# Two of the memory's key units issued in parts among the one-column products of the recurrent samples

## The chip, the cores and the metric

One NeuronCore of a Trainium2 chip runs the whole program. The metric is the device time of one execution in microseconds (us), lower is better. TensorE is called PE here, VectorE DVE, ScalarE ACT, GpSimd POOL, and SP is the engine whose queue issues the DMAs. "PEclk" is the clock that TensorE was granted: 1.00 is its upper level of 2.4 GHz, 0.50 its lower one of 1.2 GHz.

## The reference, cut to what matters

The program is one step of a two-layer decoder trunk for a prompt of 512 tokens and 8 samples of one token each, D = 1024. The change lies in layer 0, in the even mixer, whose two head groups update recurrent states, and it moves pieces of the memory's keys of the same layer:

```python
# even mixer, GLA heads (4 of 64 x 128): per sample  S = diag(f) S + k v^T ;  o = q S
o_gla, s_gla = gla_recurrence(q, k, v, log_f, s_gla)
# even mixer, RWKV-7 heads (8 of 64 x 64): per sample  S = S diag(w) + (S (-kk)) (kk*a)^T + v k^T ;  y = S r
y, s_rwkv = rwkv_recurrence(r4, decay, k4, v4, kk, a, s_rwkv)
# memory keys, needed by the cross attention that follows the mixer
kv = rmsnorm(mem, mem_norm) @ w_xkv          # (256, 1024) @ (1024, 2048)
k  = rmsnorm(kv[..., :D_MODEL], xk_norm)
```

## The kernel before, in words

Engines run their own instruction lists and wait for each other by semaphores. The program is a row of stages (`with self.stage()`); within a stage each engine's instructions stand in the order in which they were written by hand, and an engine starts a stage when the instructions that `self.ends(...)` and `self.after(...)` name are done. So the order on PE around the change is fixed by the code, not by a planner.

The key half of the memory's product is cut into 8 units of 128 output columns (`KeysAhead`). One unit is 8 matmuls of 128 x 128 weights (the raw weights in `w`) against 256 memory tokens, accumulated in one PSUM bank. These units are not the mixer's own work: they are issued ahead of time, at places of the mixer where PE would otherwise wait. Each needs its weights loaded by SP (`load`), the product on PE (`product`, matmuls on line 304), a copy to SBUF by ACT (`kept`, line 313) and a store by SP (`store`). Three weight buffers turn: unit u+3 is loaded when unit u is done. `product` takes a range of its 8 matmuls, waits for its weights when the range holds the first, and signals `ahead_done` when it holds the last:

```python
def product(self, pe, u, bank, parts=range(KT)):
    ...
    if parts[0] == 0:
        pe.wait_ge(*self.at(k.ahead_loaded[x], 16 * (u // self.RAW + 1)))
    for t in parts:
        ins = k.nc.tensor.matmul(k.ps[:, bank, 0:MEM], self.raw[x][:, t], self.rows[:, t], start=t == 0, stop=t == KT - 1)
    if parts[-1] == KT - 1:
        ins.then_inc(k.ahead_done.sem, 1)
```

Two places matter.

- **GLA samples**, the end of `gla_states`. POOL updates the 8 sample states (line 1479). PE meanwhile issues units 0 and 1 (bank 6 and 7), then waits for POOL, then reads the updated states with 32 one-column matmuls (line 1540): the state of one sample is the weight (64 rows x 128 columns), the query of that token the one moving column. ACT copies units 0 and 1 (line 313, twice) and then the samples' outputs (line 1435, twice). The next stage, `rwkv_low_rank`, opens on PE with unit 2, which waits for those last ACT copies, and goes on with the decay and gate products (line 1640).
- **RWKV samples**, the end of `rwkv_sample`. DVE finishes the new states in several steps (lines 1842 to 1849). PE issues the norm sums (line 1788), unit 7 (bank 6), waits for DVE's last step, then reads the states with 64 one-column matmuls of 64 x 64 weights (line 1799). ACT copies unit 7 and then the outputs (line 1825, twice). The next stage, `unit_inverses`, opens with transposing products on PE (line 2067) and memsets on POOL (line 1896).

The matmuls are float32, and each stands in the trace as two records (and two of the weight load on PEld).

Of the kernel before, what the change touches and what calls it, by code (L numbers as in the profile page):

```python
# [334 lines left out]
class Kernel:  # L335
# [1036 lines left out]
    def gla_states(self):  # L1372
# [18 lines left out]
        with self.stage() as block:  # L1391
# [89 lines left out]
            @block.tensor  # L1481
            def _(pe):
                self.after(pe, dve=1)
                for t in range(NC):
                    for h in range(4):
                        ins = nc.tensor.transpose(self.ps[:, (0, 1, 6, 7)[t], h * P:(h + 1) * P],
                                                  c[:, GV + h, t * P:(t + 1) * P], self.const("ident"))
                ins.then_inc(self.tensor_out2.sem, 1)
                self.tensor_out2.count += 1
                for h in range(4):  # L1490
                    ins = nc.tensor.transpose(self.ps[0:B, 4, h * P:(h + 1) * P], c[:, GV + h, T:N], self.const("ident"))
                ins.then_inc(self.tensor_out.sem, 1)
                self.ahead.sums(pe, 5)
                pe.wait_ge(self.vector_out.sem, self.vector_out.at(2))
                for t in range(NC):
                    for j in range(2):
                        ins = nc.tensor.transpose(self.ps[:, 2 + t // 2, (t % 2) * 256 + j * P:(t % 2) * 256 + (j + 1) * P],
                                                  ke[:, j, t * P:(t + 1) * P], self.const("ident"))
                ins.then_inc(self.tensor_out.sem, 1)
                pe.wait_ge(self.scalar_out.sem, self.scalar_out.at(5))  # L1500
                for t in range(NC):
                    for h in range(4):
                        rows = slice(64 * (h % 2), 64 * (h % 2) + 64)
                        at = (t % 2) * 256 + (h // 2) * P
                        ins = nc.tensor.matmul(self.ps[rows, 2 + t // 2, at:at + P],
                                               kt[:, t, (h // 2) * P + rows.start:(h // 2) * P + rows.stop],
                                               vt[:, t, h], start=True, stop=True)
                ins.then_inc(self.tensor_out.sem, 1)
                pe.wait_ge(self.scalar_out.sem, self.scalar_out.at(4))
                for b0 in range(B):  # L1510
                    for par in range(2):
                        ins = nc.tensor.matmul(self.ps[64 * par:64 * par + 64, 4 + b0 // 2, (b0 % 2) * 256:(b0 % 2) * 256 + 256],
                                               self.cst[0:B, SEL_AT + b0 * P:SEL_AT + b0 * P + 64],
                                               vs[0:B, par:4:2, :], start=True, stop=True)
                ins.then_inc(self.tensor_out.sem, 1)
                pe.wait_ge(self.vector_out.sem, self.vector_out.at(3))
                pe.wait_ge(self.vector_out2.sem, self.vector_out2.at(1))
                for h in range(4):
                    for t in range(NC):
                        cols = slice(t * P, (t + 1) * P)  # L1520
                        nc.tensor.matmul(self.ps[:, h, cols], vt[:, t, h], pt[:, 2 * (h % 2) + h // 2, cols], start=t == 0,
                                         stop=False, skip_group_check=True)
                for hp in range(2):
                    for t in range(1, NC):
                        cols = slice(t * P, (t + 1) * P)
                        for par in range(2):
                            rows = slice(64 * par, 64 * par + 64)
                            ins = nc.tensor.matmul(self.ps[:, 2 * hp + par, cols], st[rows, t - 1, hp * P:(hp + 1) * P],
                                                   qe[rows, hp, cols], start=False, stop=t == NC - 1, skip_group_check=True)
                ins.then_inc(self.tensor_out.sem, 1)  # L1530
                pe.wait_ge(self.vector_out.sem, self.vector_out.at(7))
                for u in range(2):
                    self.ahead.product(pe, u, 6 + u)
                pe.wait_ge(self.pool_out.sem, self.pool_out.at(3))
                for j in range(2):
                    for b0 in range(B):
                        at = j * B + b0
                        for par in range(2):
                            rows = slice(64 * par, 64 * par + 64)
                            ins = nc.tensor.matmul(self.ps[:, 4 + par, at:at + 1], ss[rows, b0, j],  # L1540
                                                   c[rows, GQ + j, T + b0:T + b0 + 1], start=True, stop=True)
                ins.then_inc(self.tensor_out.sem, 1)
                self.tensor_out.count += 6
# [190 lines left out]
    def rwkv_sample(self, following):  # L1734
# [14 lines left out]
        with self.stage() as block:  # L1749
# [8 lines left out]
            @block.tensor  # L1758
            def _(pe):
                self.after(pe, dve=1)  # L1760
                for j in range(4):
                    ins = nc.tensor.transpose(self.ps[0:B, 4, j * P:(j + 1) * P], c[:, RV + j, T:N], self.const("ident"))
                ins.then_inc(self.tensor_out.sem, 1)
                self.ahead.product(pe, 6, 6)
                pe.wait_ge(self.vector_out.sem, self.vector_out.at(1))
                flat = pr.rearrange("p b j i -> p (b j i)")
                for n in range(4):
                    ins = nc.tensor.matmul(self.ps[:, n, :], self.const("head_ones"), flat[:, n * 512:(n + 1) * 512],
                                           start=True, stop=True)
                ins.then_inc(self.tensor_out.sem, 1)  # L1770
                pe.wait_ge(self.scalar_out.sem, self.scalar_out.at(2))
                for j in range(4):
                    ins = nc.tensor.matmul(self.ps[:, 7, j * B:(j + 1) * B], self.const("ones"), sq[:, j, T:N], start=True, stop=True)
                ins.then_inc(self.tensor_out2.sem, 1)
                vh = vs[0:B].rearrange("p j (q i) -> p j q i", q=2)
                for b0 in range(B):
                    if b0 == 4:
                        pe.wait_ge(self.ahead_kept.sem, self.ahead_kept.at(7))
                    if b0 == 6:
                        pe.wait_ge(self.scalar_out2.sem, self.scalar_out2.at(1))  # L1780
                    for par in range(2):
                        ins = nc.tensor.matmul(self.ps[64 * par:64 * par + 64, 4 + b0 // 2, (b0 % 2) * 256:(b0 % 2) * 256 + 256],
                                               self.cst[0:B, SEL_AT + b0 * P:SEL_AT + b0 * P + 64], vh[:, :, par, :],
                                               start=True, stop=True)
                ins.then_inc(self.tensor_out.sem, 1)
                pe.wait_ge(self.vector_out.sem, self.vector_out.at(2))
                for j in range(4):
                    ins = nc.tensor.matmul(self.ps[:, j, :], self.const("ones"), sq[:, j, 0:T], start=True, stop=True)
                    if j % 2:
                        ins.then_inc(self.tensor_out2.sem, 1)  # L1790
                pe.wait_ge(self.vector_out.sem, self.vector_out.at(4))
                self.ahead.product(pe, 7, 6)
                pe.wait_ge(self.vector_out.sem, self.vector_out.at(5))
                for j in range(4):
                    for b0 in range(B):
                        at = j * B + b0
                        for par in range(2):
                            rows = slice(64 * par, 64 * par + 64)
                            ins = nc.tensor.matmul(self.ps[rows, 4 + par, at:at + 1], ss[rows, b0, j], c[rows, RR + j, T + b0:T + b0 + 1],
                                                   start=True, stop=True)  # L1800
                ins.then_inc(self.tensor_out.sem, 1)
                self.tensor_out.count += 4
                self.tensor_out2.count += 3
# [2038 lines left out]
```

## Time and profile before

| what | value |
|---|---|
| time, median of 3 runs | 2054.99 us |
| the three runs | 2050.84, 2054.99, 2059.64 us |
| profiled execution, its own time | 2050.99 us |
| its span, first to last instruction | 2049.0 us |
| mean granted TensorE clock | 0.978 |
| PE busy | 1953.4 us (95% of the span) |
| share of PE in the chain that ended last | 83% |

The profiled execution has 1.99 us outside its span, and stands 4.0 us below the median of the three runs, which lie 8.8 us apart (0.43%).

### The profile page before, as it was taken

The page shows a single profiled execution, that of the slowest core. Times are in us where ns is not written, and L with a number is a line of the kernel's source. Part 1 is how long each engine was busy: PE and PEld are TensorE (multiplying, and loading weights), DVE is VectorE, ACT ScalarE, POOL GpSimd, SP SyncE. Part 2 cuts the span into 40 slices and gives each one's busy share as a digit, 9 for nine tenths or more (in the row PEclk, how much of TensorE's full clock was granted, in tenths as well). Part 3 has the DMA queues.
Part 4 walks back from the last instruction along what each step waited for, and adds up shares of the span by engine and source line. Part 5 has one row for each costly group of instructions (what it writes and reads, how often), then busy time and mean ns, then how long its engine had stood idle before and what let it go on. Part 6 is the DMA issues. An engine that isn't in the chain of part 4 may idle for free.

```text
span 2049.0 us, 39390 instructions
## 1 busy us (share of the span) xinstructions
PE 1953.4 (95%) x17453; PEld 1823.5 (89%) x17453; DVE 1181.3 (58%) x1476; ACT 488.0 (24%) x820; POOL 229.0 (11%) x215
## 2 busy tenths in 40 slices
PE   8999889989999999999999988888899999999999
PEld 8998768878969999999999975587888699999999
DVE  6885675477546555554467447554864565555532
ACT  2322543242232111110022045444322321111000
POOL 1210131022102000001110011031321010000000
PEclk9999998999999999999999999889999999999999
DMA  5222320025452222232222232302355422222321
GB/s 211 83 83 76 101 76 3 2 105 191 155 232 91 93 92 92 92 109 87 82 86 93 82 127 90 125 15 88 141 188 207 184 93 93 92 91 96 101 98 56
DMA packets 55278, 215.38 MB, mean 105 GB/s; under 512 B 6770, under 2 KB 9458, under 8 KB 48626
## 3 DMA queue, kind: packets, MB, share of 16 engines
q1 hardware_dynamic: 55154, 213.59, 30.4%
q8 instruction: 94, 1.54, 0.3%
q14 instruction: 30, 0.25, 0.0%
HBM read 198.07 MB, written 15.50 MB: 104 GB/s over the span
## 4 chain that ended last, share of the span: by engine, by line
PE 83%; DVE 9%; ACT 3%; issue 2%; DMA 1%; POOL 1%; SPq 0%; DVEq 0%; ACTq 0%; POOLq 0%
PE ps L602 62%; PE ps L304 2%; PE ps L889 2%; PE ps L2495 1%; PE ps L1935 1%; PE ps L1928 1%; DVE w_lo L575 1%; PE ps L1325 1%; PE ps L2884 1%; DMA h<-in_mem_k 1%; DVE mx_lo L675 1%; PE ps L2466 1%; DVE w_hi L573 1%; POOL spare L982 1%; PE ps L2132 1%
## 5 line engine op out<-in xcount | busy, mean ns | idle before, releaser
L602 PE MATMUL ps<-mx_hi,w_hi 128*128 128x260 f32 x2560 | 519.1, 284 | 8.5 <-DVE w_lo L575 7.5
L602 PE MATMUL ps<-mx_hi,w_lo 128*128 128x260 f32 x2560 | 516.4, 283 | 0.0
L602 PE MATMUL ps<-mx_lo,w_hi 128*128 128x260 f32 x2560 | 515.9, 283 | 0.0
L602 PEld LDWEIGHTS ps<-mx_hi,w_hi 128*128 128x128 f32 x2560 | 396.2, 189 | 10.7 <-DVE w_lo L575 7.5
L602 PEld LDWEIGHTS ps<-mx_hi,w_lo 128*128 128x128 f32 x2560 | 395.6, 189 | 0.0
L602 PEld LDWEIGHTS ps<-mx_lo,w_hi 128*128 128x128 f32 x2560 | 394.6, 189 | 0.0
L573 DVE CAST w_hi<-w 128x1024 fp32r<-128x1024 f32 (+1 forms) x240 | 181.9, 758 | 284.2 <-PE ps L602 274.5
L575 DVE TENSOR_TENSOR w_lo<-w,w_hi 128x1024 fp32r<-128x1024 f32 (+1 forms) x240 | 310.4, 1294 | 8.2
L602 PE MATMUL ps<-hid_hi,w_hi 128*128 128x260 f32 x704 | 141.8, 283 | 0.0
L602 PE MATMUL ps<-hid_hi,w_lo 128*128 128x260 f32 x704 | 141.7, 283 | 0.0
L602 PE MATMUL ps<-hid_lo,w_hi 128*128 128x260 f32 x704 | 141.3, 282 | 0.0
L706 DVE TENSOR_TENSOR spare<-ps,rstd 128x520 f32<-128x520 f32 x88 | 61.3, 696 | 136.6 <-PE ps L602 136.0
L681 POOL TENSOR_TENSOR spare<-spare,spare 128x520 f32<-128x520 f32 x35 | 67.1, 1918 | 534.0 <-ACT spare L669 533.8
L714 DVE TENSOR_TENSOR x<-x,ps 128x520 f32<-128x520 f32 x48 | 33.4, 696 | 136.9 <-PE ps L602 136.9
L602 PEld LDWEIGHTS ps<-hid_lo,w_hi 128*128 128x128 f32 x704 | 108.6, 188 | 0.0
L602 PEld LDWEIGHTS ps<-hid_hi,w_hi 128*128 128x128 f32 x704 | 108.4, 188 | 0.0
L602 PEld LDWEIGHTS ps<-hid_hi,w_lo 128*128 128x128 f32 x704 | 108.4, 188 | 0.0
L602 PE MATMUL ps<-src_hi,w_hi 128*128 128x260 f32 x464 | 95.7, 285 | 3.3 <-ACT src_hi L1181 3.3
L602 PE MATMUL ps<-src_lo,w_hi 128*128 128x260 f32 x464 | 95.5, 285 | 0.0
L602 PE MATMUL ps<-src_hi,w_lo 128*128 128x260 f32 x464 | 95.1, 284 | 0.0
L663 ACT ACTIVATE mx_hi<-x,par 128x520 fp32r<-128x520 f32 x48 | 34.8, 732 | 244.3 <-DVE x L714 240.2
L1122 ACT ACTIVATE spare<-spare 128x520 f32<-128x520 f32 x44 | 28.2, 641 | 268.4 <-DVE spare L706 268.4
(517 smaller groups left out, 2641.2 us busy)
## 6 DMA issues: line engine op xcount, KB each, us to landing
w<-in_w_gu SPq DMA_DIRECT2D x88, 512.0 KB, 3.6
w<-in_w_in SPq DMA_DIRECT2D x56, 512.0 KB, 3.7
w<-in_w_down SPq DMA_DIRECT2D x32, 704.0 KB, 4.0
w<-in_w_xkv SPq DMA_DIRECT2D x32, 512.0 KB, 3.7
scr<-in_mem_k SPq DMA_DIRECT2D x10, 1024.0 KB, 7.6
scr<-in_mem_v SPq DMA_DIRECT2D x10, 1024.0 KB, 19.8
w<-in_w_out SPq DMA_DIRECT2D x16, 512.0 KB, 6.8
w<-in_w_xq SPq DMA_DIRECT2D x16, 512.0 KB, 4.5
```

Of the source, the lines that this page charges most:

```text
L304: ins = k.nc.tensor.matmul(k.ps[:, bank, 0:MEM], self.raw[x][:, t], self.rows[:, t], start=t == 0, stop=t == KT - 1)
L573: nc.vector.tensor_copy(hi, raw).then_inc(self.weights_hi.sem, 1)
L575: nc.vector.tensor_tensor(lo, raw, hi.bitcast(F32), ALU.subtract).then_inc(self.weights_split.sem, 1)
L602: ins = nc.tensor.matmul(self.ps[:, 2 * (o % 2) + s, 0:b - a], w[:, k, :], v[:, x, a:b], start=first, stop=last)
L663: self.nc.scalar.activation(self.mx[0][:, o], self.x[:, o], ACT.Copy, scale=gain[:, o:o + 1]).then_inc(self.x_hi.sem, 1)
L675: self.nc.vector.scalar_tensor_tensor(self.mx[1][:, o], self.x[:, o], gain[:, o:o + 1], self.mx[0][:, o].bitcast(F32), ALU.mult, ALU.subtr ...
L681: eng.tensor_tensor(self.acc, self.sq[0] if o == 1 else self.acc, self.sq[o % 3], ALU.add).then_inc(self.x_summed.sem, 1)
L706: self.nc.vector.tensor_tensor(out, self.pair(2 * (o % 2)), self.rstd[:].rearrange("p (s n) -> p s n", s=2), ALU.mult).then_inc(self.produ ...
L714: self.nc.vector.tensor_tensor(x, x, self.pair(2 * (o % 2)), ALU.add).then_inc(self.product_read[o % 2].sem, 1)
L889: ins = nc.tensor.matmul(self.ps[:, 2 * (u // 4) + m, :], mem[:, x, lo_m:hi_m], w[:, k, :], start=x == 0 and n == 0, stop=x == KT - 1 and ...
L982: nc.gpsimd.tensor_tensor(self.mem_acc, self.mem_sq[:, 0] if k == 1 else self.mem_acc, self.mem_sq[:, k], ALU.add).then_inc(self.mem_summe ...
L1122: nc.scalar.activation(gate, gate, ACT.Silu).then_inc(self.silu_done.sem, 1)
```

## The change

At the GLA samples unit 1 is cut: its first two matmuls stay ahead of the wait for POOL, and its other six are issued one by one among the one-column products, ahead of the pairs 1, 4, 7, 10, 13 and 15 of 16. At the RWKV samples unit 7 is cut in the same way: two matmuls stay ahead of the wait for DVE, and six are issued ahead of the pairs 2, 7, 12, 17, 22 and 27 of 32. No instruction is added or removed, and no other engine's list changes.

```diff
                 pe.wait_ge(self.vector_out.sem, self.vector_out.at(7))
-                for u in range(2):
-                    self.ahead.product(pe, u, 6 + u)
+                self.ahead.product(pe, 0, 6)
+                self.ahead.product(pe, 1, 7, range(0, 2))
                 pe.wait_ge(self.pool_out.sem, self.pool_out.at(3))
                 for j in range(2):
                     for b0 in range(B):
                         at = j * B + b0
+                        if at in (1, 4, 7, 10, 13, 15):
+                            part = 2 + (1, 4, 7, 10, 13, 15).index(at)
+                            self.ahead.product(pe, 1, 7, range(part, part + 1))
                         for par in range(2):
...
                 pe.wait_ge(self.vector_out.sem, self.vector_out.at(4))
-                self.ahead.product(pe, 7, 6)
+                self.ahead.product(pe, 7, 6, range(0, 2))
                 pe.wait_ge(self.vector_out.sem, self.vector_out.at(5))
                 for j in range(4):
                     for b0 in range(B):
                         at = j * B + b0
+                        if at in (2, 7, 12, 17, 22, 27):
+                            part = 2 + at // 5
+                            self.ahead.product(pe, 7, 6, range(part, part + 1))
                         for par in range(2):
```

On PE at the end of `gla_states` the list before reads as follows; the rows on line 304 are the units, those on line 1540 the one-column products, and the last two rows belong to the next stage.

```order
L304 MATMUL ps<-w 128x256 [waits ahead_loaded2,ahead_scaled,vector_out]
L304 MATMUL ps<-w 128x256 x7
L304 MATMUL ps<-w 128x256 [waits ahead_loaded0]
L304 MATMUL ps<-w 128x256 x7
L1540 MATMUL ps<-c,h 128x1 [waits pool_out]
L1540 MATMUL ps<-c,h 128x1 x31
L1628 UNCONDITIONAL_BRANCH
L304 MATMUL ps<-w 128x256 [waits ahead_loaded1,scalar_step]
```

The same place after the change (the one-column products are on line 1543 now):

```order
L304 MATMUL ps<-w 128x256 [waits ahead_loaded0]
L304 MATMUL ps<-w 128x256
L1543 MATMUL ps<-c,h 128x1 [waits pool_out]
L1543 MATMUL ps<-c,h 128x1
L304 MATMUL ps<-w 128x256
L1543 MATMUL ps<-c,h 128x1 x6
...
L304 MATMUL ps<-w 128x256
L1543 MATMUL ps<-c,h 128x1 x4
L304 MATMUL ps<-w 128x256
L1543 MATMUL ps<-c,h 128x1 x2
L1631 UNCONDITIONAL_BRANCH
L304 MATMUL ps<-w 128x256 [waits ahead_loaded1,scalar_step]
```

Six matmuls moved from ahead of the wait for POOL to places behind it, and the last of unit 1 now stands two one-column products ahead of the stage's end.

On PE at the end of `rwkv_sample`, before: unit 7 on line 304, the one-column products on line 1799, the next stage from line 2067 on.

```order
L304 MATMUL ps<-w 128x256 [waits ahead_loaded0,vector_out]
L304 MATMUL ps<-w 128x256 x7
L1799 MATMUL ps<-c,h 64x1 [waits vector_out]
L1799 MATMUL ps<-c,h 64x1 x63
L1914 UNCONDITIONAL_BRANCH
L2067 MATMUL ps<-scr,c 128x128 [waits vector_step,scalar_step]
```

The end of the same place after the change (line 1805 is line 1799 of before, line 2073 line 2067):

```order
L304 MATMUL ps<-w 128x256
L1805 MATMUL ps<-c,h 64x1 x10
L304 MATMUL ps<-w 128x256
L1805 MATMUL ps<-c,h 64x1 x10
L1920 UNCONDITIONAL_BRANCH
L2073 MATMUL ps<-scr,c 128x128 [waits vector_step,scalar_step]
```

Here too six matmuls moved behind the wait, with ten one-column products between one and the next and ten behind the last.

## Rows read from the trace of the kernel before

**Rows 1.** The page: span, and busy time by engine.

```profile
span 2049.0 us, 39390 instructions
PE 1953.4 (95%) x17453; PEld 1823.5 (89%) x17453; DVE 1181.3 (58%) x1476; ACT 488.0 (24%) x820; POOL 229.0 (11%) x215
```

**Rows 2.** Chain that ended last, GLA samples: start us, us, what.

```profile
207.26 7.10 PE ps L304 x32
214.36 4.34 PE ps L1540 x64
...
219.18 6.09 PE ps L304 x16
```

**Rows 3.** PE by stretch: from:to us, length, PE busy (records), PEclk, DMA share, GB/s.

```profile
214.00:217.00 3.00, 3.00 (x52) 1.00 0.95 294
...
219.00:224.00 5.00, 4.83 (x11) 0.50 0.63 233
224.00:226.00 2.00, 2.00 (x14) 1.00 0.00 0
```

**Rows 4.** One-column products alone by stretch: length, PE busy (records), PEld, PEclk, DMA.

```profile
214.30:217.15 2.85, 2.85 (x52) 2.85 (x52) 1.00 0.94 283
217.20:218.70 1.50, 1.48 (x16) 1.40 (x14) 0.50 1.02 336
...
282.90:285.40 2.50, 2.50 (x86) 2.50 (x88) 1.00 0.60 200
285.50:287.75 2.25, 2.25 (x44) 2.17 (x42) 0.50 0.95 286
```

**Rows 5.** PE in order of time: start us, us, engine line op, tiles [idle before <-releaser].

```profile
205.65 1.61 PE L1528 MATMUL ps<-scr 64*128 64x128 f32 x24
207.19 7.17 PE L304 MATMUL ps<-w 128*128 128x256 f32 x32
214.29 4.39 PE L1540 MATMUL ps<-c,h 64*128 64x1 f32 x64
...
227.91 1.15 PE L1640 MATMUL ps<-c,par 64*128 64x260 f32 x8 [0.69 <-ACT c L1592]
230.07 1.15 PE L1640 MATMUL ps<-c,par 64*128 64x260 f32 x8 [1.01 <-ACT c L1592]
...
279.33 3.62 PE L304 MATMUL ps<-w 128*128 128x256 f32 x16
282.87 4.89 PE L1799 MATMUL ps<-c,h 64*64 64x1 f32 x128
```

**Rows 6.** Other engines in order of time, around both places.

```profile
205.08 6.59 POOL L1479 TENSOR_TENSOR h<-h 128x2048 f32<-128x2048 f32 x1 [17.03 <-DVE h L1466]
214.40 0.39 ACT L313 ACTIVATE rstd<-ps 128x256 f32<-128x256 f32 x1 [3.01 <-PE ps L304]
227.23 1.23 DVE L1615 TENSOR_TENSOR_SCAN scr<-cst,c 128x512 f32<-128x512 f32 x1 [4.25 <-ACT c L1592]
...
278.09 2.29 DVE L1849 TENSOR_TENSOR h<-h,scr 128x2048 f32<-128x2048 f32 x1
288.27 1.92 POOL L1896 MEMSET scr<- 128x512 f32 x4 [19.76 <-ACT o L1825]
```

**Rows 7.** Line 304: duration ns min/median/max, first and last start us, forms.

```profile
L304 PEld LDWEIGHTS ps<-w x256: 186/190/337, 207.2 to 1415.7; 128*128 128x128 f32 x128
L304 PE MATMUL ps<-w x256: 379/379/793, 207.2 to 1415.9; 128*128 128x256 f32 x128
```

**Rows 8.** PE by stretch around the fall at 244.5 us, columns as in rows 3.

```profile
241.00:243.20 2.20, 0.00 (x0) 1.00 0.00 0
243.20:244.45 1.25, 1.22 (x6) 1.00 0.00 0
244.50:247.85 3.35, 3.35 (x10) 0.50 0.00 0
```

**Rows 9.** SP's DMA issue that follows the GLA samples.

```profile
218.72 0.34 SPq L1577 DMA_DIRECT2D h<-in_state_rwkv  x1
```

## Prediction

> **What bounds the kernel now.** The page comes first: PE is busy for 1953.4 of 2049.0 us [rows 1], so a change pays where PE's own time shrinks, or where PE waits. The chain that ended last then says whether the two places count: around the GLA samples it runs through PE alone (the 32 records of units 0 and 1 in 7.10 us, the 64 of the one-column products in 4.34, the ACT copies, unit 2 in 6.09 [rows 2]). So PE's speed is time there. The third view is PE by stretch. Unit 2's 16 records take 6.09 us, and the same 16 of unit 7 take 3.62 [rows 2, 5]. The stretches say why: PE is busy throughout 214 to 217 us at a granted clock of 1.00, and from 219 to 224 the clock is 0.50 [rows 3]. What PE did before the clock fell was one-column products: they start at 214.29 us [rows 5], the clock is still 1.00 up to 217.15 and is 0.50 from 217.20 on [rows 4]. So it fell 2.9 us after the last wide product, while PE looked fully busy. It comes back at 224 [rows 3].
>
> At the RWKV samples the same happens: one-column products from 282.87 us [rows 5], clock 1.00 up to 285.40 and 0.50 from 285.50 [rows 4], 2.6 us after unit 7. What follows is different, though. When the outputs are copied, at 288.27, POOL starts the memsets that open the next stage [rows 6], and the slow transposing products on PE run beside that. There only the end of the one-column products counts.
>
> **The change part by part.** It adds and removes no instruction; six matmuls (12 records) at each place move behind a wait. Every number is against the profiled execution's own 2050.99 us, which lies 4.0 below the median of the three runs.
>
> *Unit 2 at the upper clock.* If the clock holds through the mixed stretch, unit 2 takes 3.62 us in place of 6.09: **-2.47**. Nothing behind it takes this back: DVE's first scan of that stage had waited 4.25 us for ACT, which waited for PE [rows 6], so DVE has slack. If the clock falls anyway, this term is 0.
>
> *One-column products at the upper clock.* At the GLA samples 52 records show in 2.85 us at 1.00 and 16 in 1.50 us at 0.50 [rows 4]; the counts include a record or two that overlap an edge. At some 17.7 per us all 64 take 3.6, and with 0.25 for the last one's end 3.9, against 4.39 [rows 5]: **-0.5**. At the RWKV samples it is 86 in 2.50 us against 44 in 2.25 [rows 4]; at 33 per us 128 take 3.9, 4.0 with the last one's end, against 4.89 [rows 5]: **-0.9**.
>
> *Switching between the two forms.* No row shows a wide product among one-column ones, but the borders of groups price it. A record of line 304 lasts 379 ns [rows 7], so the last of the 32 that start at 207.19 and end 7.17 us later starts at 213.98; the first one-column record starts at 214.29 [rows 5], a step of 0.31 where the records of line 304 are (213.98 - 207.19)/31 = 0.22 apart. So 0.09 from wide to narrow. For narrow to wide the nearest is line 1528 to line 304: at about 0.28 us a record its last starts at 206.98 and the next at 207.19, 0.21 in place of about 0.12 for a pair [rows 5]: at most 0.09 again, and 0 if a one-column product, which streams almost nothing, leaves the weight load no longer than it is now. Per inserted matmul I take 0.09 + 0.045, for six **+0.8** at each place; the bounds are 0 (the narrow weight load hides under the wide product) and 1.1.
>
> This weighs against a rule of the Trainium skill, "TensorE: Matmul & The Clock Gate", section "Part 3: Packing small matmuls", which says that a weight load overlaps running matmuls only where their row groups differ, and speaks against mixing. By the trace that is too strict: line 304's records step by 0.22 us though each has a 0.19 us load of the same rows [rows 5, 7]. The page's estimate of 128/1.2 = 107 ns a load would make it 12 x 0.107 = 1.3 a place, and the forecast 1.0 us longer.
>
> *The copy of unit 1.* ACT now copies unit 1 when it ends, two one-column products before the stage's end, and only then the outputs. A copy takes 0.39 [rows 6]; the last four records take 4/17.7 = 0.23, so some **+0.2** lies open ahead of unit 2 (0.1 to 0.4). At the RWKV samples ten products stand behind the last part, 20 records or 0.6 us, and cover the copy: nothing, and 0.4 if that cover were gone.
>
> *The waits that lose cover.* POOL's update ends at 205.08 + 6.59 = 211.67 us [rows 6]. Before, PE came to that wait at 214.2; now after 20 records, at 207.19 + 20 x 0.22 = 211.6. I take **+0.05** (0 to 0.3, should POOL be late). Behind the wait in PE's queue stand all one-column products and unit 2, so a late POOL now costs in full. At the RWKV samples PE has done two matmuls at 279.33 + 4 x 0.22 = 280.2, and DVE's last step ends at 278.09 + 2.29 = 280.38 [rows 6]: **+0.1** to 0.2.
>
> *DMAs.* Unit 1 ends some 4 us later, so its store and the load of unit 4 (which uses its neighbour's buffer) go out later on SP, ahead of the RWKV state load that followed at 218.72 [rows 9]. Unit 4 is multiplied only after 243.2 [rows 8] and the state is used in a later stage still: nothing, with more than 20 us of cover. The output weights' loads behind unit 7's store wait 3 us more for a projection that comes after three more stages: nothing.
>
> **Sum.** GLA samples -2.47 - 0.5 + 0.8 + 0.2 + 0.05 = -1.9; RWKV samples -0.9 + 0.8 + 0.1 = 0. In all **-1.9 us**: 2049.1 on the profiled execution's footing, and 2054.99 - 1.9 = **2053** on that of the median, which I give.
>
> **The rivals.** *The clock falls within the mixed stretch* (the other side). Then the wide parts run at half speed too. For the clock holding: at 227 to 231 us PE ran narrow products of 1.15 us with pauses of 0.69 and 1.01 [rows 5], the clock having come back at 224 [rows 3], and it took no fall there; the one-column gaps are now 0.7 us long. Against: at 243.2 PE had 1.25 us of wide products after a pause, and the clock still fell at 244.5 [rows 8]. Price: if it falls 2.9 us after the unbroken run, at 211.6 + 2.9 = 214.5, then of the stretch that would end at 211.7 + 3.6 + 12 x 0.216 + 0.8 = 218.7 some 4.2 us are left; the wide records and the switches, nearly half of it, take twice, one-column ones 17.7 against 10.7 per us, 1.65 times, so together some +3.5, and unit 2 gains nothing: +0.2 for the copy, end at 222.4 against 218.72, **+3.7**. At the RWKV samples, falling at 280.2 + 2.6 = 282.8 with 5.0 us left and 33 against 19.6 per us, **+4.1**. At the first place alone: 2050.99 + 3.7 = 2054.7 (2058.7 by the median); at the second alone -1.9 + 4.1 = +2.2, 2053.2 (2057.2); at both +7.8, 2058.8 (2062.8). It decides as soon as the fall comes before unit 2 starts: losing 2.47 alone turns -1.9 into +0.6.
>
> *Every inserted weight load lies open.* 24 records x 0.19 us [rows 7] in place of the 1.6 in the sum: +3.0, so +1.1 in all, 2052.1 (2056.1). Against it is the 0.22 step of line 304.
>
> *The change does nothing that lasts*: the clock falls later, in unit 2, and the time goes there. Then about half of 2.47 comes back: -0.7, 2050.3 (2054.3).
>
> **How the numbers follow.** The clock holds at both places 0.40; falls in one 0.28; falls in both 0.17; falls later 0.10; loads open 0.05. The range must hold the first case on either footing (with switching at 0, 2047.5) and falls at one place on the median's (2058.7) and most of both (2062.8): 2047 to 2061. A measurement of this kernel tells about 0.5%, 10 us, from no change (the runs alone lie 8.8 apart), and no case reaches that: faster 0.03, same 0.93, slower 0.04, the ends left for what I have not seen.
>
> **What would show it.** Right: a clock of 1.00 from the start of unit 0 to the end of unit 2, unit 2's 16 records in about 3.6 us, the two samples' stretches some 0.8 longer than their parts, ACT's copy of unit 1 just ahead of the outputs' copies, POOL's memsets at about the same time after unit 7's start as before. Wrong: 0.50 inside either mixed stretch, wide records there 0.43 apart, or PE waiting for POOL by more than 0.3. The forecast itself fails if the clock falls at other places by more than here, since the two places hold only some 3 us together.

## The result, and the profile after

The change made the kernel slower by a little: median 2061.16 us in 15 runs against 2053.79 us of before in 15, estimated ratio 1.0028 with a 95% interval of 1.0016 to 1.0041, that is 3 to 8 us (the medians themselves lie 7.4 us apart). The forecast was a gain of 1.9 us, 2053 us in a range of 2047 to 2061; the measured median lies just above that range, and the time moved the other way. The page of the profile after, where [rows 1] stand for before:

```profile
span 2055.4 us, 39390 instructions
PE 1962.0 (95%) x17453; PEld 1825.7 (89%) x17453; DVE 1181.4 (57%) x1476; ACT 487.6 (24%) x820; POOL 228.0 (11%) x215
```

The instructions are as many as before, PE is busy for 8.6 us more, and DVE, ACT and POOL are as they were: the loss is PE's own time.

Two stretches are compared in every profile below. **T1** goes from the first record of unit 0 to the first low-rank product (line 1640 before, 1643 after), **T2** from the first record of unit 7 to POOL's first memset of the next stage. Before they are 225.20 - 207.19 = 18.01 us and 288.27 - 279.33 = 8.94 us [rows 5, 6]. Unit 2 and the first low-rank product of before, PE in order of time:

```profile
219.18 6.09 PE L304 MATMUL ps<-w 128*128 128x256 f32 x16 [0.49 <-ACT o L1435]
225.20 2.02 PE L1640 MATMUL ps<-c,par 64*128 64x260 f32 x16
```

After the change, PE in order of time (start us, us, engine line op, tiles, [idle before <-releaser]) at the GLA samples, then the first rows of the RWKV samples and POOL's opening of the stage behind them:

```profile
207.63 4.58 PE L304 MATMUL ps<-w 128*128 128x256 f32 x20
212.17 0.39 PE L1543 MATMUL ps<-c,h 64*128 64x1 f32 x4
212.49 0.70 PE L304 MATMUL ps<-w 128*128 128x256 f32 x2
213.12 0.83 PE L1543 MATMUL ps<-c,h 64*128 64x1 f32 x12
213.88 0.70 PE L304 MATMUL ps<-w 128*128 128x256 f32 x2
...
218.34 1.22 PE L304 MATMUL ps<-w 128*128 128x256 f32 x2
219.49 1.02 PE L1543 MATMUL ps<-c,h 64*128 64x1 f32 x8
220.44 1.22 PE L304 MATMUL ps<-w 128*128 128x256 f32 x2
221.59 0.59 PE L1543 MATMUL ps<-c,h 64*128 64x1 f32 x4
222.68 6.29 PE L304 MATMUL ps<-w 128*128 128x256 f32 x16 [0.50 <-ACT o L1435]
228.91 2.02 PE L1643 MATMUL ps<-c,par 64*128 64x260 f32 x16
...
284.08 1.03 PE L304 MATMUL ps<-w 128*128 128x256 f32 x4
285.04 0.40 PE L1805 MATMUL ps<-c,h 64*64 64x1 f32 x8
...
296.76 1.45 POOL L1902 MEMSET scr<- 128x512 f32 x3 [25.18 <-ACT o L1831]
```

T1 is now 228.91 - 207.63 = 21.28 us, 3.27 more. The inserted pairs of records take 0.70 us up to 217 and 1.22 from 218 on, and unit 2 still takes 6.29. PE by stretch says why; the columns are those of [rows 3]:

```profile
212.20:217.65 5.45, 5.45 (x56) 1.00 0.86 307
217.70:222.10 4.40, 4.40 (x24) 0.50 0.01 4
222.70:227.90 5.20, 5.20 (x12) 0.50 0.92 312
228.00:229.00 1.00, 1.00 (x7) 1.00 0.09 33
...
285.00:289.30 4.30, 4.30 (x76) 1.00 0.52 213
289.40:296.20 6.80, 6.80 (x66) 0.50 0.00 0
```

The clock was 1.00 for the first 5.45 us of the mixed stretch, fell inside it, and was back only at 228, when some 12 of unit 2's 16 records had run. At the RWKV samples it held for 4.30 us, then the last 6.80 us of the stretch ran at 0.50, wide products included, and POOL opens the next stage that much later: T2 = 296.76 - 284.08 = 12.68 us, 3.74 more than before. Together the two stretches lose 7.0 us; the spans of the two profiled executions differ by 2055.4 - 2049.0 = 6.4.

### The profile page after: what moved, and what is told of

Read it like the earlier page. It is cut to its first block, busy times and chain, and to the rows that moved or that the text cites. A ratio compares the mean times of both kernels' runs of the same rounds, so it can differ in the third digit from the quotient of the medians.

```text
span 2055.4 us, 39390 instructions
## 1 busy us (share of the span) xinstructions
PE 1962.0 (95%) x17453; PEld 1825.7 (89%) x17453; DVE 1181.4 (57%) x1476; ACT 487.6 (24%) x820; POOL 228.0 (11%) x215
## 3 DMA queue, kind: packets, MB, share of 16 engines
q8 instruction: 94, 1.54, 0.3%
## 4 chain that ended last, share of the span: by engine, by line
PE 83%; DVE 10%; ACT 3%; issue 2%; POOL 1%; DMA 1%; DVEq 0%; ACTq 0%; SPq 0%; POOLq 0%
PE ps L602 62%; PE ps L304 2%; PE ps L889 2%; PE ps L2501 2%; PE ps L1941 1%; PE ps L1934 1%; DVE w_lo L575 1%; PE ps L1325 1%; PE ps L2890 1%; DVE mx_lo L675 1%; PE ps L2463 1%; PE ps L2472 1%; PE ps L2454 1%; DVE w_hi L573 1%; POOL spare L982 1%
```

## The experiments

Two theories of the loss. **S**: each switch between wide and one-column products costs some 0.26 us (in the rows above 212.49 to 213.88 is 1.39 us for two wide records and twelve one-column ones, which at their own steps of 0.22 and 0.057 would take 1.12), and the clock falls inside the mixed stretch, so that wide products and unit 2 run at half speed. Its rivals: **C**, the clock alone did it; **D**, the places disturb each other or the transfers that go out later.

| kernel | T1 us | T2 us | ratio to before, 95% interval |
|---|---|---|---|
| before | 18.01 | 8.94 | 1 |
| the change | 21.28 | 12.68 | 1.0028, 1.0016 to 1.0041 |
| the change, second profile | 21.28 | 12.48 | one run |
| GLA samples alone mixed | 19.62 | 7.96 | 1.0013, 1.0001 to 1.0025 |
| RWKV samples alone mixed | 18.03 | 12.41 | 1.0018, 1.0004 to 1.0032 |
| mixed, inserted products twice | 19.34 | 12.49 | one run |
| one group, products twice | 19.48 | 10.99 | one run |
| one group in the middle | 15.31 | 8.40 | 0.9985, 0.9973 to 0.9996 |
| the same, second time | 15.28 | 8.25 | 0.9990, 0.9976 to 1.0003 |
| two groups | 15.57 | 8.54 | 0.9995, 0.9980 to 1.0010 |
| one group, late | 16.97 | 10.09 | one run |
| one group at the GLA samples alone | 15.28 | 8.99 | 0.9992, 0.9982 to 1.0002 |
| one group at the RWKV samples alone | 18.02 | 8.25 | 0.9999, 0.9987 to 1.0011 |

T1 and T2 are read from one profile of each kernel as above, by the starts of the same records. T2 of a place left unchanged differs by when the clock falls: 8.94 and 8.99 us where it fell among the one-column products, 7.96 where it fell behind them, at 291.8 us.

**One place at a time.** The first kernel keeps the change at the GLA samples and takes it back at the RWKV samples, the second the other way round:

```diff
-                self.ahead.product(pe, 7, 6, range(0, 2))
+                self.ahead.product(pe, 7, 6)
...
-                        if at in (2, 7, 12, 17, 22, 27):
-                            part = 2 + at // 5
-                            self.ahead.product(pe, 7, 6, range(part, part + 1))
```

> Only the GLA samples are changed. In the profiles of before and of the change, the time from the first record of unit 0 to the first low-rank product is 18.0 and 21.3 us (T1), and from the first record of unit 7 to POOL's first memset 8.9 and 12.7 us (T2). Theory S (six switches of some 0.26 us each, and a clock that falls inside the mixed stretch): T1 19.5 to 22, T2 8.9, ratio to before 1.001 to 1.002. Rival D (the two places slow each other, or later loads on SP cost the time): T1 about 18, or T2 longer than 8.9 although nothing there is changed.

> Only the RWKV samples are changed. S: T1 18.0 (16 to 18.5), T2 11 to 13, ratio 1.001 to 1.002, and the two single changes add up to the whole one. D: T2 about 8.9.

Each place is slower by itself, by 0.13% and 0.18%, and the place left alone loses nothing (T1 18.03 against 18.01, T2 7.96 against 8.94); the sum, 0.31%, fits that of the whole change, 0.28%, though the intervals of the single ratios begin just above 1. As far as these two stretches go, D falls. In the GLA kernel the clock fell later than in the change: PE at 1.00 up to 220.1, 6.3 us after the one-column products began, unit 2 takes 5.33, and T1 is 19.62 in place of 21.28:

```profile
213.80:220.10 6.30, 6.30 (x63) 1.00 0.56 208
220.20:223.10 2.90, 2.90 (x15) 0.50 0.00 0
```

So the point of the fall differs from execution to execution, and the price with it.

**The changed kernel once more**, no edit.

> The changed kernel once more, for a second profile. S: 0.50 begins inside one or both mixed stretches again, at another point than before (the first profile: 6.0 and 4.3 us after the unbroken run), T1 17 to 22, T2 9.9 to 13. If the first profile was an exception: T1 16.8, T2 9.9, the values of the kernel with doubled products less 2.6.

The fall came 5.8 us into the mixed stretch at the GLA samples (one-column products from 212.58, 0.50 from 218.4; the first profile, by the same count, 5.5 us in and not the 6.0 of the expectation), T1 21.28, T2 12.48:

```profile
212.60:218.40 5.80, 5.80 (x61) 1.00 0.81 294
218.50:222.20 3.70, 3.70 (x18) 0.50 0.00 0
```

The first profile was no exception: in all three profiles with the mixed order at the GLA samples the clock fell inside the stretch, and so it did in all three at the RWKV samples (4.3 to 4.8 us in).

**Held clock, six switches or one.** To keep the clock up whatever the order, each inserted matmul is issued twice; the first copy goes to columns of a bank that nobody reads, so 12 records at each place are additional work. One kernel does this in the order of the change, the other has all of them in one group in the middle.

```diff
+    def again(self, pe, u, out, parts):
+        for t in parts:
+            self.k.nc.tensor.matmul(out, self.raw[(u + 2) % self.RAW][:, t], self.rows[:, t], start=True, stop=True)
...
                         if at in (1, 4, 7, 10, 13, 15):
                             part = 2 + (1, 4, 7, 10, 13, 15).index(at)
+                            self.ahead.again(pe, 1, self.ps[:, 4, 128:128 + MEM], range(part, part + 1))
                             self.ahead.product(pe, 1, 7, range(part, part + 1))
```

> Order of the change, but each of the six inserted matmuls is issued twice (the first copy into a part of a bank that nobody reads): 12 records or 2.6 us of work more at each place. S: with more wide work between the one-column products the clock stays at 1.00 at both places; with six switch pairs of 0.26 T1 = 15.2 + 1.3 + 2.6 + 0.2 = 19.3, T2 = 8.4 + 1.3 + 2.6 = 12.3. Rival C (switches cost next to nothing, the clock alone did it): T1 18.0, T2 11.0. If the clock falls here too: T1 over 21.

> The same twelve wide matmuls at each place as in the kernel that issues the inserted ones twice, but in one group in the middle of the one-column products. S: clock 1.00, T1 17.9, T2 11.0, so 1.3 us less at each place than mixed (five switch pairs). C: no difference.

In the mixed kernel PE by stretch shows 1.00 through both places and through unit 2 (222.70 to 226.40):

```profile
207.00:222.40 15.40, 15.23 (x110) 1.00 0.30 111
222.70:226.40 3.70, 3.67 (x18) 1.00 0.82 259
280.40:292.40 12.00, 11.82 (x157) 1.00 0.22 89
```

With the clock held, its rows in order of time show the price of a switch (line 310 is the additional copy, line 304 the part itself, line 1548 the one-column products):

```profile
212.95 0.83 PE L1548 MATMUL ps<-c,h 64*128 64x1 f32 x12
213.71 0.70 PE L310 MATMUL ps<-w 128*128 128x256 f32 x2
214.25 0.59 PE L304 MATMUL ps<-w 128*128 128x256 f32 x2
214.77 0.83 PE L1548 MATMUL ps<-c,h 64*128 64x1 f32 x12
...
221.84 0.39 PE L1548 MATMUL ps<-c,h 64*128 64x1 f32 x4
222.73 3.72 PE L304 MATMUL ps<-w 128*128 128x256 f32 x16 [0.50 <-ACT o L1439]
```

One round takes 214.77 - 212.95 = 1.82 us. Unmixed, four wide records take 4 x 0.216 = 0.86 and twelve one-column ones 0.68 (0.057 each; 52 in 2.85 us [rows 4], a few of which overlap an edge), 1.54 together; a switch there and back costs 0.28. The first wide pair after a switch is 0.70 long, the second 0.59: the step out of the first record is 0.32 in place of 0.216. The rest lies on either side of the wide records. The rows of the weight loads (PEld) in the changed kernel show where: at a switch the load of the first wide record starts with its product, 212.49 (inside a stream it starts 0.21 us ahead of it, with the product before), and that of the first one-column product comes behind 0.33 us without any load.

```profile
212.49 0.30 PEld L304 LDWEIGHTS ps<-w 128*128 128x128 f32 x2
213.11 0.75 PEld L1543 LDWEIGHTS ps<-c,h 64*128 64x128 f32 x12 [0.33 <-issue]
```

The Trainium skill, "TensorE: Matmul & The Clock Gate", section "Part 3: Packing small matmuls", has weight loads overlap running matmuls only where row groups differ, or, in the same section, where they go to the background weight buffer, which I had left out; at a switch the trace agrees with the first, for the loads there do not run ahead. The estimate of 1.3 us a place that I had worked out from the Trainium skill's 107 ns a load (the same page, section "LDWEIGHTS (loading the stationary operand)") is nearer to the 1.7 measured (6 x 0.28) than my 0.8, but in part by luck: a load lasts 0.19 us in the trace [rows 7], and the same count with that gives 12 x 0.19 = 2.3.

The group kernel confirms it at the RWKV samples, where both kernels stay at 1.00: T2 is 12.49 against 10.99, 1.50 us for five switch pairs, 0.30 each. (A switch pair is one change to the wide form and one back.) At the GLA samples the stretch up to the last one-column product, 221.84 + 0.39 - 207.04 = 15.19 us in the mixed kernel, is 13.72 in the group kernel (222.66 + 1.95 - 210.89): 1.47 again. T1 of that kernel, 19.48, missed what S expected: its clock was 0.50 from 225.1 to 228.3, in unit 2, which then took 5.33 us.

```profile
210.89 4.58 PE L304 MATMUL ps<-w 128*128 128x256 f32 x20
222.66 1.95 PE L1547 MATMUL ps<-c,h 64*128 64x1 f32 x32
225.11 5.33 PE L304 MATMUL ps<-w 128*128 128x256 f32 x16 [0.50 <-ACT o L1439]
```

```profile
225.10:228.30 3.20, 3.19 (x8) 0.50 0.98 314
```

So more wide work in a block did not keep the clock up to the end. At the upper clock a switch pair costs 0.28 to 0.30 us, and C falls as the whole cause. Beside a kernel that holds its clock, the clock is the larger part of the loss; worked out as if the additional records cost only their steps, the changed kernel's T1 less the mixed one's without the 12 additional records is 21.28 - (19.34 - 2.59) = 4.5 us, T2 12.68 - (12.49 - 2.59) = 2.8 us.

**One group in the middle.** The six matmuls behind the wait, with the additional copies gone:

```diff
-                        if at in (1, 4, 7, 10, 13, 15):
-                            part = 2 + (1, 4, 7, 10, 13, 15).index(at)
-                            self.ahead.product(pe, 1, 7, range(part, part + 1))
+                        if at == 8:
+                            self.ahead.product(pe, 1, 7, range(2, KT))
...
-                        if at in (2, 7, 12, 17, 22, 27):
-                            part = 2 + at // 5
-                            self.ahead.product(pe, 7, 6, range(part, part + 1))
+                        if at == 16:
+                            self.ahead.product(pe, 7, 6, range(2, KT))
```

> The same six matmuls moved behind the wait, but in one group in the middle of the one-column products: one pair of switches in place of six, and each one-column run is half as long. S: the clock stays at 1.00 through the GLA samples, T1 = 7.1 + 3.65 + 0.3 + 0.5 + 3.6 = 15.2 to 15.6; T2 8.3 to 8.8; some 3 us below before, ratio 0.998 to 0.999. If the clock falls whatever the order: T1 18 to 20, T2 9 to 11, ratio about 1.

> One group in the middle at both places, timed a second time. S: T1 15.3, T2 8.4 in the profile, ratio 0.998 to 0.9992.

PE in order of time at the GLA samples (line 1542 is line 1540 of before):

```profile
207.60 4.58 PE L304 MATMUL ps<-w 128*128 128x256 f32 x20
212.14 1.95 PE L1542 MATMUL ps<-c,h 64*128 64x1 f32 x32
214.02 2.86 PE L304 MATMUL ps<-w 128*128 128x256 f32 x12
216.81 1.95 PE L1542 MATMUL ps<-c,h 64*128 64x1 f32 x32
219.26 3.72 PE L304 MATMUL ps<-w 128*128 128x256 f32 x16 [0.50 <-ACT o L1435]
222.91 2.02 PE L1642 MATMUL ps<-c,par 64*128 64x260 f32 x16
```

The same stretches at the granted clock:

```profile
207.60:218.70 11.10, 11.10 (x98) 1.00 0.47 167
219.20:222.90 3.70, 3.64 (x16) 1.00 0.97 339
```

1.00 throughout, unit 2 in 3.72 us against 6.09 [rows 5, 2], T1 = 222.91 - 207.60 = 15.31, and T2 8.40 against 8.94. That is 3.2 us less than before by the two stretches, and the runs show 0.15% (3 us), with an interval clear of 1; the second timing gives 0.10%, whose interval takes in 1. At the GLA samples all three profiles with one group show 1.00 from unit 0 to the end of unit 2 (T1 15.28 to 15.31). At the RWKV samples the fall is put off and not prevented: it comes 0.4 to 0.8 us behind POOL's first memset, where T2 has ended (in this profile at 286.2 us), and the transposing products of the next stage then take 5.47 us in place of the 3.84 of the mixed kernel with its clock held. The same idea, one-column runs broken by wide work, pays where they are broken once and not six times. Why a block keeps the clock up at the GLA samples and the spread order does not is not shown: the wide records are as many, and the one-column runs of the spread order are shorter.

**Two groups, a late group, one place.** Variants of that edit: groups of three at 5 and 10 (10 and 21); the group at 14 of 16 (28 of 32); the group at one place alone.

> The six matmuls in two groups of three at each place. S: clock 1.00 at the GLA samples, one switch pair more than with one group: T1 15.3 + 0.3 = 15.6, T2 8.4 + 0.3 = 8.7; ratio 0.998 to 0.9995, between one group and before. If a switch costs nothing: T1 15.3, T2 8.4.

> One group of six, but behind 14 of the 16 (28 of the 32) sample pairs, so that the one-column products stand nearly unbroken as before the change. S: the clock falls again near the end of the one-column run or inside the group in most executions: T1 16 to 19, T2 8.5 to 11. If only the number of switches counted: T1 15.3, T2 8.4, as with the group in the middle.

> One group in the middle at the GLA samples alone; the RWKV samples as before the change. S: T1 15.3 (profile), T2 8 to 9 as before, ratio 0.998 to 0.999, no worse than the group at both places, since at the RWKV samples a switch pair and the later wait eat what the clock gives. If the group at the RWKV samples earned half of the gain: about 0.9993.

> One group in the middle at the RWKV samples alone; the GLA samples as before the change. S: T1 16.5 to 18.5, T2 8.4; in before T2 is 8.0 to 9.0 by when the clock falls, so a ratio of 0.9995 to 1.0003, no difference that can be told. If the gain of the group at both places came from here: 0.9985 to 0.9993.

Two groups cost 0.26 us more in T1 than one, the switch pair once more; T2 is 0.14 and 0.29 more than in the two profiles with one group at both places (the first of these two waited 0.15 us for DVE, as told below). The late group has as few switches as the middle one and yet loses 1.66 us in T1. PE by stretch, and then in order of time:

```profile
213.00:216.40 3.40, 3.40 (x58) 1.00 0.98 340
216.55:219.85 3.30, 3.30 (x9) 0.50 0.12 50
219.95:225.50 5.55, 5.05 (x29) 1.00 0.58 171
```

```profile
213.13 3.29 PE L1542 MATMUL ps<-c,h 64*128 64x1 f32 x56
216.34 4.54 PE L304 MATMUL ps<-w 128*128 128x256 f32 x12
```

After 56 one-column records without a break the clock fell as the group began, and its 12 records took 4.54 us in place of 2.86. So, by this one profile, where the wide work stands counts apart from the number of switches. The group at the GLA samples alone has T1 15.28, at the RWKV samples alone T2 8.25; their ratios, 0.9992 and 0.9999, cannot be told from 1 one by one. Whether the RWKV group adds anything stays open; by T2 (8.25 to 8.40 against 7.96 to 8.99 in the profiles whose RWKV samples are as before) it is within what the moment of the fall does.

## Why the prediction was wrong

The step that failed is the choice between the cases: "the clock holds" was made the likeliest (0.40), and the rival that the clock falls at both places (0.17) came true: 0.50 from 217.7 us inside the first mixed stretch and from 289.4 inside the second. Its price was 7.8 us, and the stretches lost 7.0. That the two are so near is in part luck: the fall came later than that price has it, and each switch cost twice as much. The rows that were set for the clock holding, narrow products with pauses of 0.7 and 1.0 us [rows 5], were streams of 64 rows by 260 columns and no likeness of one-column products; the row against, a fall in spite of 1.25 us of wide products [rows 8], followed at least 2.2 us in which PE was idle. Neither was like the mixed stretch, so the rows of before gave little ground for setting 0.40 on the one side.

- *The moment of the fall*, taken as 2.9 and 2.6 us after the unbroken run, was off: the mixed stretch held 1.00 for 5.45 and 4.30 us. The inserted products did put the fall off, but did not prevent it, and were then themselves slowed. That the stretch had only grown too long is not the whole of it: with the products doubled it lasts 10.7 us and holds 1.00. What decides stays open.
- *Unit 2 at the upper clock*, -2.47: came out as +0.2 (6.29 us against 6.09) because the clock fell, and was near right where the clock held (3.72 us against the 3.62 of the sum, in the one-group kernel).
- *One-column products at the upper clock*, -0.5 and -0.9: right in size where the clock holds. In the two kernels with one place mixed, the place left as before kept 1.00 to the last 0.2 us of its one-column products or longer: the 64 records of the GLA samples took 3.76 us and the 128 of the RWKV samples 3.90, against 4.39 and 4.89 [rows 5]. The forecast had 3.9 and 4.0.

```profile
218.11 3.76 PE L1540 MATMUL ps<-c,h 64*128 64x1 f32 x64
286.59 3.90 PE L1802 MATMUL ps<-c,h 64*64 64x1 f32 x128
```

- *Switching*, +0.8 a place with bounds 0 and 1.1: measured 1.7 to 1.8, outside the bounds. The border from narrow to wide was priced by the step into line 304 alone; that the step out of the first wide record is longer too was hidden in the mean of 31 steps. The extra is in the 0.70 against 0.59 above.
- *So even with a held clock* the gain of 1.9 would have been far smaller, by estimate: T1 16.75 and T2 9.90 by the kernel with doubled products less its 12 records, against 18.01 and 8.94, is -1.26 + 0.96 = -0.3 us.
- *The copy of unit 1*, +0.2: 0. The pause ahead of unit 2 is 0.50 us after the change, in the mixed kernel with a held clock, and in the group kernel alike.
- *The lost cover of the waits*: right in size. The last of the 20 wide records starts at 207.63 + 4.58 - 0.38 = 211.83 and the one-column products at 212.17, a step of 0.34: 0.03 over a bare switch of 0.31 is what the wait for POOL took. At the RWKV samples the step from line 304 into the one-column products, 285.04 against a last start of 284.08 + 1.03 - 0.38 = 284.73, is 0.31, that of a bare switch: 0 in place of 0.1 to 0.2. But the second profile of the change has 285.40 against 284.95, a step of 0.45 behind DVE's last step, and of the ten profiles with unit 7 cut six show such a wait, of 0.14 to 0.20 us: there the term was right.
- *The DMAs*: nothing in the runs speaks against it. The next units start after the same 3.65 us of waiting for ACT before and after the change (243.23 and 246.94 us), and with each place changed alone, the other keeps its stretch.
- *The range* ended at 2061.0; both places falling, carried to the median, had been worked out as 2062.8, and its 0.17 was left outside.

## What to carry to other kernels

Wide matmuls put among narrow ones can keep TensorE's clock up, but each change of form costs (here 0.28 us there and back), so try breaking a long narrow run once, in its middle, with a block, before breaking it at every third product; here the block was worth 2.7 us at the GLA samples and 0.10 to 0.15% of the whole. Read the step of the first record behind such a border by itself and not in the mean of its group. And where a clock level decides the sign, price the case in which the inserted work is itself slowed, and let the range reach it.

## What was not expected of the hardware

A wide matmul behind a narrow one pays twice at a border: its own weight load starts only with it (0.70 against 0.59 us for a pair of records), and the next narrow one's only after 0.33 us without a load, at the same clock of 1.00 and with PE shown busy throughout. And PE busy for 5.45 of 5.45 us, with eight of its records wide, was still followed by a fall to 0.50, while two unbroken one-column runs of 1.95 us around 2.86 us of wide products were not, in three profiles of three; around 5.45 us of wide products, in the one profile there is of that, they were followed by a fall again, at about 225.0 us, just ahead of unit 2.
